# Expert weights: another order of ring slots, whole transfers only, and a second engine that begins refills

### What does this kernel compute?

```python
D_MODEL = 1024; SEQ = 256; N_EXPERTS = 32; EXPERT_TOPK = 2; D_EXPERT = 512

def hier_moe(h, w_rg, b_rg, w_re, b_re, w_g, w_u, w_d):
    ...
    combine = jnp.einsum('nk,nke->ne', weights,
                         jax.nn.one_hot(expert_id, N_EXPERTS, dtype=jnp.float32)).astype(h.dtype)
    y = jnp.zeros_like(hf)
    for e in range(N_EXPERTS):
        act = jax.nn.silu(hf @ w_g[e]) * (hf @ w_u[e])
        y = y + combine[:, e:e + 1] * (act @ w_d[e])
    return y.reshape(B, S, D)
```

### Which lines change?

The slots made of several areas go, and the first load covers 20 tiles instead of 22. One slot is used once instead of three, by tile 19. The slot of the stored residual gets the ninth place in the turn instead of the last. Each refill is one whole transfer. From the tile on whose slot held a tile of the third pair or later, every second refill is begun by ScalarE, at three places of its program in each pair. On TensorE half of the scatter goes ahead of the up products, the rest is split around the turning of the product, and the gather goes between the two down products. The store and reload of `rope`, needed for a dropped slot, go too.

```diff
-AHEAD, BESIDE, SPREAD, KEPT = range(R + RX, R + RX + 4)
-FIRST_SLOTS = (R + 5, R + 3, R + 2, 0, 1, 2, 3, 4, 5, AHEAD, R, R + 1, 6, 7, 8, 9, 10, R + 4, 11, BESIDE, SPREAD, KEPT)
-ONCE = {3: SPREAD, 6: AHEAD, 7: BESIDE}
+AHEAD, KEPT = R + RX, R + RX + 1
+FIRST_SLOTS = (R + 5, R + 3, R + 2, 0, 1, 2, 3, 4, 5, AHEAD, R, R + 1, 6, 7, 8, 9, 10, R + 4, 11, KEPT)
+ONCE = {19: AHEAD}
...
+    again.insert(8, again.pop(again.index(KEPT)))
...
-def pieces(t):
-
-    return {3: 4, 7: 2, EARLY: 2, EARLY + 1: 2}.get(t - T_EXP, 1)
...
+BY_ACT = [t for t in range(T_EXP + EARLY, T_LAYERS) if t % 2 != T_EXP % 2 and BEFORE[t] >= T_EXP + 24]
...
-    for h in range(2):
-        for ex in range(2):
-            t = T_EXP + EARLY + ex
-            if h:
-                slot_free(sp, g, t)
-            else:
-                sp.wait_ge(g.s["half_used"], 2)
-            sp.dma_start(g.ring[SLOT[t]][:, h * D:(h + 1) * D], w[t][:, h * D:(h + 1) * D]).then_inc(g.slot_filled[SLOT[t]], 16)
-    for t in range(T_EXP + EARLY + 2, T_LAYERS):
+    for t in range(T_EXP + EARLY, T_LAYERS):
+        if t in BY_ACT:
+            continue
         slot_free(sp, g, t)
         sp.dma_start(g.ring[SLOT[t]][:, :], w[t]).then_inc(g.slot_filled[SLOT[t]], 16)
...
             pe_columns(e, g, tile + 2 * half, b, 4, x(half), half == 0, half == 1)
+        if p:
+            pe_scatter(e, g, p - 1, 0)
         for half in range(2):
             pe_columns(e, g, tile + 4 + 2 * half, b + 1, 4, x(half), half == 0, half == 1)
         if p:
-            pe_scatter(e, g, p - 1, 0)
-            if not last:
-                pe_scatter(e, g, p - 1, 1)
+            pe_scatter(e, g, p - 1, 1, (0, 1))
         e.wait_ge(s["act_ready"], p + 1)
...
-        if last:
-            pe_scatter(e, g, p - 1, 1)
+        if p:
+            pe_scatter(e, g, p - 1, 1, (2, 3))
...
+        e.wait_ge(s["a_copied"], p + 1)
+        pe_columns(e, g, tile + 8, b, EC, a, True, True)
         if p < CHUNKS - 1:
             e.wait_ge(s["pick_ready"], p + 2)
             pe_gather(e, g, 2 - b)
-        e.wait_ge(s["a_copied"], p + 1)
-        pe_columns(e, g, tile + 8, b, EC, a, True, True)
         e.wait_ge(s["put_ready"], p + 1)
         pe_columns(e, g, tile + 10, b + 1, EC, a, True, True)
...
+def act_refill(e, g, first):
+
+    for t in BY_ACT:
+        if first <= BEFORE[t] - T_EXP < first + 4:
+            slot_free(e, g, t)
+            e.dma_start(g.ring[SLOT[t]][:, :], g.dram["weights"][t]).then_inc(g.slot_filled[SLOT[t]], 16)
...
         e.activation(g.act[:, :], g.bank[b][:, :], ACT.Silu).then_inc(s["silu_done"], 1)
+        act_refill(e, g, 12 * p)
         e.wait_ge(s["act_turned"], p + 1)
         e.copy(g.a_s[:, :], g.bank[b][:, :]).then_inc(s["a_copied"], 1)
         e.wait_ge(s["put_turned"], p + 1)
         e.copy(g.put[:, :], g.bank[b + 1][:, 0:S]).then_inc(s["put_ready"], 1)
+        act_refill(e, g, 12 * p + 4)
         if p < PAIRS - 1:
             act_place(e, g, p + 1)
         for n in ("col_a", "col_b"):
             e.wait_ge(s[n], 6 * p + 5)
         e.copy(g.gy[:, 0:512], g.bank[b][:, :]).then_inc(s["gy_act"], 1)
+        act_refill(e, g, 12 * p + 8)
```

More of the change, by code:

```diff
@@ L184, in slots @@
         before.append(last.get(n, -1))
-        uses[n], last[n] = use[-1] + pieces(t), t
+        uses[n], last[n] = use[-1] + 1, t
     return slot, use, before
 SLOT, USE, BEFORE = slots()
+BY_ACT = [t for t in range(T_EXP + EARLY, T_LAYERS) if t % 2 != T_EXP % 2 and BEFORE[t] >= T_EXP + 24]
 SEMS = ("x_in prm_in prm_late ones_set none_set cst_in late_in tab_in pos_in pool_in row_out bias_in mask_in slots_in result_out slots_freed ada_freed "
@@ L194 @@
         "row_max row_exp prob mixed1 "
-        "mix_half o_half col_a col_b half_used x_kept rope_kept pick_ready pickw_ready gathered x_dve gy_act gy_dve "
+        "mix_half o_half col_a col_b x_kept pick_ready pickw_ready gathered x_dve gy_act gy_dve "
         "silu_done act_ready act_turned a_copied put_turned put_ready last_scattered "
@@ L228, in __init__ @@
         self.s = {n: sem(n) for n in SEMS}
-        self.slot_filled = [sem(f"slot_filled_{i}") for i in range(R + RX + 4) if i != BESIDE]
-        self.slot_filled.insert(BESIDE, self.slot_filled[AHEAD])
+        self.slot_filled = [sem(f"slot_filled_{i}") for i in range(R + RX + 2)]
         self.bank_full = [sem(f"bank_full_{i}") for i in range(8)]
@@ L309, in filled @@
     def filled(self, e, t):
-        both = [o + T_EXP for o in ONCE if ONCE[o] in (AHEAD, BESIDE)]
-        e.wait_ge(self.slot_filled[SLOT[t]], 16 * (sum(map(pieces, both)) if t in both else USE[t] + pieces(t)))
+        e.wait_ge(self.slot_filled[SLOT[t]], 16 * (USE[t] + 1))
         return self.ring[SLOT[t]]
@@ L414, in memory @@
     g.ring += [g.area(f"ringx{n}", TILE) for n in range(RX - 1)] + [g.pool_a]
-    g.ring += [x_all[:, 2 * KC * P:4 * KC * P], (x_all[:, KC * P:2 * KC * P], g.gy[:, :]),
-               (g.act[:, :], g.a_s[:, :], g.rope[:, :], g.p("pool_w")), g.x_t]
+    g.ring += [x_all[:, 2 * KC * P:4 * KC * P], g.x_t]
     assert KC * P == D == TILE // 2
@@ L529, in slot_free @@
             sp.wait_ge(g.s["ada_placed"], 12)
[L530 to L534, removed]
         elif SLOT[t] == KEPT:
@@ L555, in sp_program @@
     for t in [*range(T_EXP), *(T_EXP + n for n in FIRST_TILES)]:
-        if SLOT[t] == BESIDE:
+        if SLOT[t] == KEPT:
             sp.wait_ge(g.s["h_scaled"], 2 * KC)
@@ L559, in sp_program @@
         slot_free(sp, g, t)
-        if pieces(t) == 1:
-            sp.dma_start(g.ring[SLOT[t]][:, :], w[t]).then_inc(g.slot_filled[SLOT[t]], 16)
-        else:
-            width = TILE // pieces(t)
-            for h in range(pieces(t)):
-                sp.dma_start(g.ring[SLOT[t]][h], w[t][:, h * width:(h + 1) * width]).then_inc(g.slot_filled[SLOT[t]], 16)
-    for h in range(2):
-        for ex in range(2):
-            t = T_EXP + EARLY + ex
-            if h:
-                slot_free(sp, g, t)
-            else:
-                sp.wait_ge(g.s["half_used"], 2)
-            sp.dma_start(g.ring[SLOT[t]][:, h * D:(h + 1) * D], w[t][:, h * D:(h + 1) * D]).then_inc(g.slot_filled[SLOT[t]], 16)
-    for t in range(T_EXP + EARLY + 2, T_LAYERS):
+        sp.dma_start(g.ring[SLOT[t]][:, :], w[t]).then_inc(g.slot_filled[SLOT[t]], 16)
+    for t in range(T_EXP + EARLY, T_LAYERS):
+        if t in BY_ACT:
+            continue
         slot_free(sp, g, t)
@@ L958, in pe_columns, with pe_scatter @@
         for ex in range(2):
[L959 to L965, removed]
+            ins = e.matmul(g.bank[bank][ex * SLOTS:(ex + 1) * SLOTS, :], stat(m, ex),
+                           pair[ex][:, m * 512:(m + 1) * 512], start=first and m == 0, stop=last and m == blocks - 1)
             if m == blocks - 1:
                 ins.then_inc(g.s["col_b" if ex else "col_a"], 1)
-def pe_scatter(e, g, p, half):
+def pe_scatter(e, g, p, half, at=range(4)):
     gy, put = g.gy, g.put
     e.wait_ge(g.s["gy_dve" if half else "gy_act"], p + 1)
-    for oc in range(4 * half, 4 * half + 4):
+    for oc in range(4 * half + at[0], 4 * half + at[-1] + 1):
         ins = e.matmul(g.bank[4 + oc // 2][:, (oc % 2) * S:(oc % 2 + 1) * S], gy[:, oc * P:(oc + 1) * P], put[:, :],
@@ L993, in pe_experts @@
         tile, b = T_EXP + 12 * p, 2 * (p % 2)
-        last = p == PAIRS - 1
         x = lambda half: lambda m, ex: g.x_s[:, 4 * half + m, ex * SLOTS:(ex + 1) * SLOTS]
@@ L2273, in dve_layer @@
     cos, sin = (g.rope[:, o:o + S].unsqueeze(1).to_broadcast([P, 2, S]) for o in (0, S))
-    e.wait_ge(s["rope_kept"], 32)
     for i in range(4):
@@ L2578, in pool_program @@
     e.wait_ge(s["bias_in"], 32)
-    e.wait_ge(s["rope_ready"], 2)
-    e.dma_start(g.dram["rope"], g.rope[:, :]).then_inc(s["rope_kept"], 16)
     g.full(e, "pol", 3)
@@ L2585, in pool_program @@
     e.dma_start(g.pool_a[:, 0:2 * NM * HB], g.dram["cst"][:, CST["pool_a"][1]:]).then_inc(s["mask_in"], 16)
-    e.dma_start(g.rope[:, :], g.dram["rope"]).then_inc(s["rope_kept"], 16)
     early, late = CST["lnmask"][0], CST["pool_a"][0]
@@ L2693 @@
     dram["x_kept"] = nc.dram_tensor("x_kept", (P, KC * S), F32, kind="Internal").ap()
-    dram["rope"] = nc.dram_tensor("rope_kept", (P, 2 * S), F32, kind="Internal").ap()
     out = nc.dram_tensor("out", (P, KC * S), F32, kind="ExternalOutput").ap()
```

### What does the profiler show before the change?

The page is one execution under the profiler, slowest core; times in us unless marked ns, Lnnn a source line. Parts: engine busy times, 40 slices in busy tenths (PEclk is TensorE's granted clock), DMA queues, the critical chain, the costliest instruction groups (busy, mean ns, idle before and its releaser), DMA issues.

```text
span 1377.7 us, 21079 instructions
## 1 busy us (share of the span) xinstructions
PE 1329.3 (96%) x8758; PEld 1003.9 (73%) x8758; DVE 634.7 (46%) x1423; ACT 298.0 (22%) x595; POOL 9.0 (1%) x20
## 2 busy tenths in 40 slices
PE   8999999999999988888999999999999999999997
PEld 5888886453343334333588789999998878999996
DVE  2477465121001000010378847775455784777454
ACT  2234102112111111111243521220013352122000
POOL 0000000000000000000000000000000000000000
PEclk9999999999999999999999999999999999999999
DMA  9997787899999999999954144445444414454510
GB/s 392 363 414 269 302 355 258 330 421 420 421 421 421 421 421 421 421 421 421 420 224 154 62 153 153 172 165 173 164 155 153 153 62 153 154 183 156 182 62 32
DMA packets 52545, 365.15 MB, mean 265 GB/s; under 512 B 6225, under 2 KB 6529, under 8 KB 9441
## 3 DMA queue, kind: packets, MB, share of 16 engines
q1 hardware_dynamic: 49680, 355.49, 65.5%
q10 hardware_dynamic: 1888, 5.04, 1.3%
q0 software_dynamic: 880, 3.24, 0.6%
HBM read 359.28 MB, written 2.37 MB: 263 GB/s over the span
## 4 chain that ended last, share of the span: by engine, by line
PE 83%; DMA 14%; DVE 1%; ACT 1%; issue 0%; DVEq 0%; SPq 0%
PE bank L1224 26%; PE bank L647 20%; PE bank L962 15%; DMA ring<-in_weights 10%; PE bank L659 5%; DMA ringx<-in_weights 4%; PE bank L975 2%; PE bank L1369 2%; PE bank L1160 2%; PE bank L775 2%; PE bank L947 1%; PE bank L1273 1%; PE bank L1324 1%; PE bank L719 1%; PE bank L1350 1%; PE bank L1337 1%
## 5 line engine op out<-in xcount | busy, mean ns | idle before, releaser
L962 PE MATMUL bank<-ring,cst 128*64 128x512 f32 x632 | 174.6, 594 | 13.9 <-DMA ring<-in_weights 9.8
L647 PE MATMUL bank<-h,ring 128*128 128x256 f32 x832 | 184.1, 381 | 0.1
L647 PEld LDWEIGHTS bank<-h,ring 128*128 128x128 f32 x832 | 157.2, 190 | 22.4 <-issue 1.7
L962 PEld LDWEIGHTS bank<-ring,cst 128*64 128x64 f32 x632 | 55.8, 137 | 104.1 <-issue 104.1
L1224 PE MATMUL bank<-hid,ring 128*128 128x128 f32 x912 | 115.6, 276 | 0.0
L1224 PE MATMUL bank<-h,ring 128*128 128x128 f32 x896 | 113.8, 276 | 0.0
L2144 DVE TENSOR_TENSOR act<-act,bank 128x512 f32<-128x512 f32 x16 | 11.0, 688 | 220.8 <-PE bank L962 220.8
L1224 PEld LDWEIGHTS bank<-hid,ring 128*128 128x128 f32 x912 | 108.6, 192 | 0.0
L962 PE MATMUL bank<-ringx,cst 128*64 128x512 f32 x272 | 100.6, 594 | 7.0 <-DMA ring<-in_weights 5.7
L1224 PEld LDWEIGHTS bank<-h,ring 128*128 128x128 f32 x896 | 107.0, 192 | 0.1
L962 PE MATMUL bank<-ring,a_s 128*64 128x512 f32 x328 | 92.4, 596 | 3.2 <-ACT a_s L1529 3.2
(11 more groups left out here) (397 smaller groups left out, 1846.6 us busy)
## 6 DMA issues: line engine op xcount, KB each, us to landing
ring<-in_weights SPq DMA_DIRECT2D x264, 1024.0 KB, 12.1
ringx<-in_weights SPq DMA_DIRECT2D x49, 1024.0 KB, 26.0
pool_a<-in_weights SPq DMA_DIRECT2D x9, 1024.0 KB, 26.1
x<-in_weights SPq DMA_DIRECT2D x9, 1024.0 KB, 26.0
x<-in_x SPq DMA_DIRECT2D x1, 1024.0 KB, 5.1
pool_a<-in_cst ACTq DMA_DIRECT2D x1, 1024.0 KB, 6.3
bias<-bias_rows POOLq DMA_DIRECT2D x1, 1024.0 KB, 17.0
x_all<-in_weights SPq DMA_DIRECT2D x1, 1024.0 KB, 6.7
```

Of the source, the lines that this page charges most:

```text
L647: ins = e.matmul(u.ap[:, 0:S], w[:, k * width + j * P:k * width + (j + 1) * P], acts[:, k, :], start=k == 0, stop=k == kc - 1)
L962: ins = e.matmul(g.bank[bank][ex * SLOTS:(ex + 1) * SLOTS, :], stat(m, ex), block, start=first and m == 0, stop=last and m == blocks - 1)
```

### How long did it take before?

| | before |
|---|---|
| time, median of 3 runs | 1379.33 us (1378.82 to 1379.94) |
| the profiled execution's own time | 1379.51 us |
| its span in the trace | 1377.7 us |
| TensorE busy | 1329.3 us (96%) |
| VectorE busy | 634.7 us (46%) |
| ScalarE busy | 298.0 us (22%) |
| chain that ended last | PE 83%, DMA 14%, DVE 1%, ACT 1% |
| read from memory | 359.28 MB |

### Did it help?

New time over old: 1.0034, so close to no change.

| | before | after |
|---|---|---|
| median of 7 runs each | 1379.2 us (1378.51 to 1379.94) | 1383.88 us (1382.71 to 1384.62) |
| the profiled execution's own time | 1379.51 us | 1382.71 us |
| its span | 1377.7 us | 1380.9 us |
| second block's first product begins (chain) | 680.10 us | 683.81 us |

The ratio is 1.0034, with a 95% interval of 1.0025 to 1.0043: slower by 4.7 us. The profiled execution of the changed kernel is its fastest, so the two traces show only 3.2 us of that in their own times; where the other 1.5 us lie they cannot show. What they show arises in the experts: the second block begins 3.71 us later, and from there to the end the changed kernel needs 0.5 us less.

The account below looks back on a forecast made before the run. The prediction took the weights' transfers, with DMA queues full at 421 GB/s, to set the expert stage's end. Sum: 1379.3 - 1.1 (start) - 1.6 (tail) = 1376.6 us, range 1372.8 to 1381.0.

Parts of the forecast that it names:

- The start of the stream: Expert stage's first refills: giving slots back at once makes the weight stream unbroken sooner, tile 27 landing 1.1 us earlier.
- The tail: Work behind the expert stage's last up tiles: half a scatter moves ahead of the up product, saving 1.6 us.
- ScalarE's queue: Expert-stage refills begun by ScalarE: adds no bandwidth, since the engines are full already; no term in the sum.
- The way to a slower time: Expert-stage refills: ScalarE's odd tiles run ahead, even ones come late, tail starts 5 us later, 1381.6 us; slower 0.17.

### Why was the prediction wrong?

The forecast was 1376.6 us, 2.7 us faster, and the kernel took 1383.9, 4.7 us slower. Its two gains were real, and a cost of some 6 to 7 us that it counted as zero lay on top: with all refills begun by SyncE and the rest of the change kept, the kernel took 1376.77 us, which is the forecast to 0.2 us.

The main cause is the handing of every second refill, from the third pair on, to ScalarE, whose queue lagged, so that the tile the end waited for landed behind tiles wanted later. That kernel, with the handing over alone undone, took 7.1 us less than the changed kernel and 2.7 us less than the one before; with the handing over alone added to the kernel before, it took 1382.95 us, 3.5 us more.

**The start of the stream, forecast as 1.1 us earlier.** The reasoning was that slots which are given back at once make up for two tiles fewer ahead, and that a given tile, 27, would land at 258.7 instead of 259.8 us. It held, with a little more: the DMA engines are full from 245 us on instead of from about 257, and tile 27 landed at 259.7 instead of 261.4. With all refills begun by SyncE, 1.2 us of the lead were left when the last up tiles came (660.26 instead of 661.47 us). The later gather did not eat it up.

**The tail, forecast as 1.6 us shorter.** Half a scatter moved ahead of the up product. From the last up tiles to the second block the changed kernel takes 17.23 us instead of 18.63, so 1.40 us went: 1.7 us of scatter left this stretch, and the two down products, now further apart, took 7.34 us instead of 7.02.

**ScalarE's queue, put at nothing because the engines are full already.** This step failed. Its premise is true, as the stream ran at 421 GB/s with one queue and with two. But a full stream does not fix in which order the tiles land, and the end waits for one tile, not for the sum. In one queue the tiles landed in the order in which TensorE wants them. With two, each moved the same bytes (2.09 MB each in 10 us), and the queue that was behind stayed behind. With the tiles counted in the order in which TensorE wants them, the first one that ScalarE began is 43. It was begun behind ScalarE's silu, 3.5 us after its slot was free, and landed together with tile 46; at the end the last up tile, 187, landed at 666.4 us together with tile 190, which is wanted later. At that moment 2.27 MB more had been moved than in the kernel with one queue, 5.4 us of the stream. Another 0.9 us of stream was lost between 285 and 305 us, where ScalarE's late first refills left the DMA engines short of work (7.68 MB moved instead of 8.19).

The Trainium skill, in "DMA: Bandwidth & Descriptors", section "Issuing engines are not separate DMA queues", says that transfers begun by different engines run on the same 16 DMA engines and interleave; the unchanged 421 GB/s and the even split agree. The Trainium skill, in the section "Queues, rings and completion order" of the same page, says that each DMA engine takes the queues that have work in turn; the 50.4% and 50.2% of the two queues agree with that.

**The way to a slower time, named beforehand.** The prediction had given it a chance of 0.17: two queues share the engines, and the tiles lose their order. That much is what happened. It had the sides exchanged, with ScalarE's tiles running ahead because its queue is empty; in the trace all 24.6 us that TensorE waited for transfers fell on ScalarE's tiles, so they ran behind. It put the cost at 5 us, "more" where ScalarE leaves the queue idle; the order cost 5.4, and the loss between 285 and 305 us came on top. Its price for this way, 1381.6 us, lay outside its own range, which ended at 1381.0.

That the last pairs' order is what is paid for was shown by a kernel in which ScalarE begins refills in the first three quarters only: 1378.46 us, 5.4 us less than the changed kernel. What keeps the lag up was shown less fully. That it is set by the first refills is read from the landings and from the equal bytes of the two queues from 305 to 640 us (70.60 and 70.24 MB). Holding SyncE back until ScalarE was ready took most of the misplaced bytes away (183.93 MB in front of the last up tiles instead of 185.81), but at 1384.74 us, because the hold itself made the stream 6.5 us later. Giving ScalarE's refills, the first ones above all, an earlier place in its program was not tried.

### What carries over to other kernels?

Where transfers already fill the DMA engines, as here at 421 GB/s, a second issuing queue adds no bandwidth but can take away an order, the one in which a single queue delivered; ask which tile the end waits for, and what may now land before it. An engine with work of its own may begin its first transfers late, and here that lag stayed as long as both queues had work. When one part of a change is put at zero, run it alone: here it was larger than all other parts together, with the other sign.

### What did the runs show of the hardware?

Two queues that both had transfers waiting moved bytes nearly one to one (2.09 and 2.09 MB in 10 us, 70.60 and 70.24 MB from 305 to 640 us), although one was three tiles behind from its first refill on; in that time it did not catch up. The sum stayed at 421 GB/s. In the later part of the stage, from 500 to 640 us, a 1 MB transfer took 36 to 42 us from issue to landing with two queues, and 27 us with one, at the same rate of bytes. The 27 us are not the whole wait: with one queue most of SyncE's issuing instructions themselves took 2.1 us late in the stage, against 0.3 to 0.4 us at its start.
